# Rotary halves exchanged by transfers between on-chip buffers, with each tile's sum made two tiles later

**Trace summary.** One profiled execution on the slowest core, in us unless ns is written; L12 is line 12 of the kernel. 1 busy time (PEld: TensorE's weight loads), 2 busy tenths in 40 slices (PEclk: granted clock), 3 DMA queues, 4 the chain that ended last, 5 costly groups with the idle time before them and its releaser, 6 DMA issues. The chain is left out here.

```text
span 2577.1 us, 29111 instructions
## 1 busy us (share of the span) xinstructions
PE 2480.2 (96%) x11057; PEld 1897.4 (74%) x11057; DVE 1387.2 (54%) x2469; ACT 924.6 (36%) x1583; POOL 163.7 (6%) x127
## 2 busy tenths in 40 slices
PE   8999999999999999999999999999889988899999
PEld 6666788868888866667888688887556555688887
DVE  5666555455544466665554555544754564655532
ACT  3345322243222233443223422222555553433321
POOL 0000000111110000100001011100000000000000
PEclk9999999999999999999999999999999999999999
DMA  4221233323333412222333233344121211233332
GB/s 146 68 66 58 74 123 119 111 82 122 116 114 128 136 64 66 66 66 74 120 117 115 82 116 122 114 127 135 50 70 50 67 58 37 86 95 98 98 118 87
DMA packets 68362, 242.15 MB, mean 94 GB/s; under 512 B 7638, under 2 KB 8918, under 8 KB 68224
## 3 DMA queue, kind: packets, MB, share of 16 engines
q1 hardware_dynamic: 66240, 234.44, 28.7%
q0 software_dynamic: 832, 3.75, 0.4%
q10 hardware_dynamic: 1152, 2.10, 0.2%
HBM read 238.12 MB, written 2.13 MB: 93 GB/s over the span
## 5 line engine op out<-in xcount | busy, mean ns | idle before, releaser
L482 PE MATMUL bank<-HH,WH 128*128 128x512 f32 x2088 | 869.5, 416 | 32.0 <-DVE HL L1403 24.3
L484 PE MATMUL bank<-HH,WL 128*128 128x512 f32 x2088 | 821.2, 393 | 0.0
L483 PE MATMUL bank<-HL,WH 128*128 128x512 f32 x2088 | 819.9, 393 | 0.0
L1377 DVE TENSOR_TENSOR WL<-WR,WH 128x1024 fp32r<-128x1024 f32 (+2 forms) x401 | 493.0, 1230 | 367.1 <-ACT WH L898 366.9
L898 ACT ACTIVATE WH<-WR 128x1024 fp32r<-128x1024 f32 (+2 forms) x401 | 415.8, 1037 | 647.7 <-PE bank L484 556.0
L482 PEld LDWEIGHTS bank<-HH,WH 128*128 128x128 f32 x2088 | 395.9, 190 | 174.4 <-issue 98.6
L483 PEld LDWEIGHTS bank<-HL,WH 128*128 128x128 f32 x2088 | 396.3, 190 | 88.4 <-issue 15.9
L484 PEld LDWEIGHTS bank<-HH,WL 128*128 128x128 f32 x2088 | 395.1, 189 | 85.1
L482 PE MATMUL bank<-FH,WH 128*128 128x512 f32 x528 | 206.6, 391 | 0.0
L484 PE MATMUL bank<-FH,WL 128*128 128x512 f32 x528 | 205.7, 390 | 0.0
L483 PE MATMUL bank<-FL,WH 128*128 128x512 f32 x528 | 205.5, 389 | 0.0
(11 more groups left out here) (288 smaller groups left out, 2731.9 us busy)
## 6 DMA issues: line engine op xcount, KB each, us to landing
WR<-in_weights SPq DMA_DIRECT2D x433, 512.0 KB, 3.5
WR<-in_weights SPq DMA_DIRECT2D x8, 384.0 KB, 3.0
xT<-in_x SPq DMA_DIRECT2D x8, 256.0 KB, 7.3
out_x<-xT ACTq DMA_DIRECT2D x8, 256.0 KB, 3.8
WINN<-bias_vectors POOLq DMA_DIRECT2D x1, 1824.0 KB, 7.3
STRIP<-bias_vectors POOLq DMA_DIRECT2D x1, 1024.0 KB, 6.9
WR<-in_weights SPq DMA_DIRECT2D x8, 128.0 KB, 2.3
AUX<-in_aux SPq DMA_DIRECT2D x1, 768.0 KB, 9.5
```

The costliest lines, as they stand in the source:

```text
L482: e.matmul(bank, hi, hi_x[:, k0 + k, :], start=first and k == ks[0], stop=False)
L483: e.matmul(bank, hi, lo_x[:, k0 + k, :], start=False, stop=False)
L484: mm = e.matmul(bank, lo, hi_x[:, k0 + k, :], start=False, stop=last and k == ks[-1])
L1377: e.tensor_tensor(m.WL[:, r, k0:k1, :], m.WR[:, r, k0:k1, :], m.WH[:, s, k0:k1, :].bitcast(F32), ALU.subtract).then_inc(*c.up("split_lo", ...
```

**Old kernel.**

| what | value |
|---|---|
| median of 3 runs | 2584.86 us (2580.86 to 2585.41) |
| profiled execution | 2578.88 us, span 2577.1 us |
| TensorE matmul busy | 2480.2 us, 96% of the span |
| VectorE busy | 1387.2 us, 54% |
| ScalarE busy | 924.6 us, 36% |
| GpSimd busy | 163.7 us, 6% |
| HBM traffic | 93 GB/s over the span |

**Computes.**

```python
def partial_rope(t, cos, sin):           # ROT_DIM = 16, HEAD_DIM = 64
    half = ROT_DIM // 2
    x1, x2, rest = tf[..., :half], tf[..., half:ROT_DIM], tf[..., ROT_DIM:]
    return concatenate([x1 * c - x2 * s, x2 * c + x1 * s, rest], axis=-1)

for l in range(2):
    h = rms_norm(x, g_pre_mix[l])
    z = h @ w_in[l]
    q, k, v, cb, cc, cx, ga, gb = jnp.split(z, splits, axis=-1)
    q = partial_rope(q.reshape(b, s, 16, 64), cos, sin)
    k = partial_rope(k.reshape(b, s, 4, 64), cos, sin)
    y_attn = band_attention(q, k, v, attn_sink[l]) @ w_attn_proj[l]
    y_conv = (cb * short_conv(cc * cx, conv_w[l])) @ w_conv_proj[l]
    ...
```

**Change tried.** The matmul with the matrix of signs goes. ScalarE issues four transfers per tile instead, each of 8 partitions of 512 values, that copy the rotary halves from the scaled tile into a buffer with the halves exchanged; the other partitions of that buffer are set to zero by GpSimd once per layer. The signs go into the sines, once, at the start. Scaled tile, cosine product and exchanged tile have two buffers each, in memory that is not yet used at that stage. The sine product and the sum of q tile j are put into tile j + 2, those of the last two into the first tile of the convolution; those of the k tiles go into the first q tile.

```diff
+def rope_slot(name):
+    return name[2] % 2
...
+        self.ROPE = [sb(f"ROPE{i}", [P, 2, S], offset=r0 + (KT * (i + 1) - 2) * S * 4) for i in range(4)]
+        self.raw, self.cosine, self.swap = ([self.ROPE[i][:, x, :] for x in range(2)] for i in range(3))
+        self.rope_sin = self.ROPE[3][:, 0, :]
...
 # TensorE
-    def rotate(*name):
-        take_misc("rot", *name)
-        e.wait_ge(*c.at("rope_raw", *name))
-        e.matmul(m.misc[:, :], m.AUX[:, AUX1["rot"]:AUX1["rot"] + P], m.tmp[0], start=True, stop=True).then_inc(
-            *c.up("rotated", ("rotated", *name)))
...
-        e.wait_ge(*c.at("loaded", "aux1"))
-        later(lambda: rotate("k", l, 0), lambda: rotate("k", l, 1), lambda: turn_v(l, 0))
+        later(lambda: None, lambda: None, lambda: turn_v(l, 0))
         whole(chunk(("v", l, 1), m.HH, m.HL))
         later(lambda: turn_v(l, 1))
         for j in range(KT):
             whole(chunk(("q", l, j), m.HH, m.HL))
-            later(lambda j=j: rotate("q", l, j))
         late()
...
 # ScalarE
+    def exchange(*name):
+        slot, half = rope_slot(name), 8
+        if name[0] == "k":
+            e.wait_ge(*c.at("swap_zero", name[1]))
+        e.wait_ge(*c.at("rope_raw", *name))
+        for h in range(2):
+            for x in range(2):
+                to, of = 64 * h + half * x, 64 * h + half * (1 - x)
+                e.dma_start(m.swap[slot][to:to + half, :], m.raw[slot][of:of + half, :]).then_inc(
+                    *c.up(f"exchanged{slot}", *([("exchanged", *name)] if h and x else []), by=16))
...
         split_hi(first + 4)
+        exchange("k", l, 0)
+        exchange("k", l, 1)
         whole(chunk(("v", l, 1)))
         for j in range(KT):
             whole(chunk(("q", l, j)))
+            later(lambda j=j: exchange("q", l, j))
...
 # VectorE
+    def signed_sine():
+        sine = m.AUX[:, AUX1["sin"]:AUX1["sin"] + S]
+        e.tensor_reduce(m.ST[:, 0:1], m.AUX[:, AUX1["rot"]:AUX1["rot"] + P], AX.X, ALU.add).then_inc(*c.up("rope", ("rot_sign",)))
+        e.wait_ge(*c.at("rot_sign"))
+        e.tensor_scalar(sine, sine, m.ST[:, 0:1], -1.0, ALU.mult, ALU.mult).then_inc(*c.up("rope", ("sine",)))
+        e.wait_ge(*c.at("sine"))
...
     def rope_turned(dst, *name):
-        e.wait_ge(*c.at("rotated", *name))
-        e.tensor_tensor(m.tmp[2], m.misc[:, :], m.AUX[:, S:2 * S], ALU.mult).then_inc(
-            *c.up("rope", ("misc_free", "rot", *name)))
-        e.wait_ge(*c.at("misc_free", "rot", *name))
-        e.tensor_tensor(dst, m.tmp[1], m.tmp[2], ALU.add).then_inc(*c.up("rope", ("roped", *name)))
+        slot = rope_slot(name)
+        if name[2] or name[0] == "q":
+            e.wait_ge(*c.at("roped", *(...)))
+        e.wait_ge(*c.at("exchanged", *name))
+        e.tensor_tensor(m.rope_sin, m.swap[slot], m.AUX[:, S:2 * S], ALU.mult).then_inc(*c.up("rope", ("rope_sin", *name)))
+        e.wait_ge(*c.at("rope_sin", *name))
+        e.tensor_tensor(dst, m.cosine[slot], m.rope_sin, ALU.add).then_inc(*c.up("rope", ("roped", *name)))
...
+        if l == 0:
+            signed_sine()
...
         rope_raw(k_at(0), "k", l, 0)
-        split_lo(first + 4)
         e.wait_ge(*c.at("done", N["v", l, 0]))
         v_raw(l, 0)
-
-        def keys():
-            rope_turned(k_at(0), "k", l, 0)
-            rope_raw(k_at(1), "k", l, 1)
-        later(keys, lambda: rope_turned(k_at(1), "k", l, 1), lambda: v_turned(l, 0))
+        split_lo(first + 4)
+        e.wait_ge(*c.at("done", N["k", l, 1]))
+        rope_raw(k_at(1), "k", l, 1)
+        later(lambda: None, lambda: None, lambda: v_turned(l, 0))
         whole(chunk(("v", l, 1), lambda: v_raw(l, 1)))
-        later(lambda: v_turned(l, 1))
+        later(lambda: v_turned(l, 1), lambda: rope_turned(k_at(0), "k", l, 0), lambda: rope_turned(k_at(1), "k", l, 1))
         for j in range(KT):
             whole(chunk(("q", l, j), lambda j=j: rope_raw(m.ZQ[:, j, :], "q", l, j)))
-            later(lambda j=j: rope_turned(m.ZQ[:, j, :], "q", l, j))
-        late()
+            if j:
+                later(lambda j=j: rope_turned(m.ZQ[:, j - 1, :], "q", l, j - 1))
+        later(lambda: None, lambda: rope_turned(m.ZQ[:, KT - 1, :], "q", l, KT - 1))
...
 # GpSimd
     for l in range(LAYERS):
+        if l:
+            e.wait_ge(*c.at("done", N["down", l - 1, KT - 1, 2]))
+        for x in range(2):
+            e.memset(m.swap[x], 0.0).then_inc(*c.up("swap_zero", *([("swap_zero", l)] if x else [])))
```

More of the change, by code:

```diff
@@ L1405, in write_xl @@
             *c.up("h_lo", ("h", "ffn" if v % 2 else "mix", v // 2, k)))
+    def signed_sine():
[4 more added lines that the diff above has]
+        e.wait_ge(*c.at("sine"))
     def rope_raw(dst, *name):
-        scale = -(64 ** -0.5) if name[0] == "k" else 1.0
-        e.scalar_tensor_tensor(m.tmp[0], bank_of(*name), scale, m.RX, ALU.mult, ALU.mult).then_inc(
+        scale, slot = -(64 ** -0.5) if name[0] == "k" else 1.0, rope_slot(name)
+        e.scalar_tensor_tensor(m.raw[slot], bank_of(*name), scale, m.RX, ALU.mult, ALU.mult).then_inc(
             *c.up("rope", ("rope_raw", *name), ("acc_free", *name)))
         e.wait_ge(*c.at("rope_raw", *name))
-        e.tensor_tensor(m.tmp[1], m.tmp[0], m.AUX[:, 0:S], ALU.mult).then_inc(*c.up("rope", ("rope_cos", *name)))
+        e.tensor_tensor(m.cosine[slot], m.raw[slot], m.AUX[:, 0:S], ALU.mult).then_inc(*c.up("rope", ("rope_cos", *name)))
     def rope_turned(dst, *name):
-        e.wait_ge(*c.at("rotated", *name))
-        e.tensor_tensor(m.tmp[2], m.misc[:, :], m.AUX[:, S:2 * S], ALU.mult).then_inc(
-            *c.up("rope", ("misc_free", "rot", *name)))
-        e.wait_ge(*c.at("misc_free", "rot", *name))
-        e.tensor_tensor(dst, m.tmp[1], m.tmp[2], ALU.add).then_inc(*c.up("rope", ("roped", *name)))
+        slot = rope_slot(name)
+        if name[2] or name[0] == "q":
+            e.wait_ge(*c.at("roped", *(("q", name[1], name[2] - 1) if name[2] and name[0] == "q" else ("k", name[1], 1 - int(name[0] == "k")))))
+        e.wait_ge(*c.at("exchanged", *name))
+        e.tensor_tensor(m.rope_sin, m.swap[slot], m.AUX[:, S:2 * S], ALU.mult).then_inc(*c.up("rope", ("rope_sin", *name)))
+        e.wait_ge(*c.at("rope_sin", *name))
+        e.tensor_tensor(dst, m.cosine[slot], m.rope_sin, ALU.add).then_inc(*c.up("rope", ("roped", *name)))
     def v_raw(l, t):
```

**Predicted.** TensorE, 96% busy, sets the pace: 17.4 us of rotations and 3.5 us of waits leave, 20.9 us at most, less 2 us put back, about 19 us, giving 2566 us, range 2560 to 2573.

**Outcome.** The edit saved 0.76% of the run time.

The changed kernel took 2562.81 us (median of 4 runs, 2561.38 to 2564.26) against 2582.86 us (4 runs, 2578.56 to 2585.41): a ratio of 0.9924, 95% interval 0.9911 to 0.9937. It is 20 us faster. In a second set of runs it took 2563.82 us against 2580.97 us, 0.9929 (0.9917 to 0.9942), 17 us faster. The executions differ in their mean granted TensorE clock, as a share of full speed: at a mean of 0.987 those of the kernel before took 2580.6 to 2581.1 us and those of the changed one 2561.4 to 2561.8, at 0.985 they took 2584.3 to 2585.4 and 2563.1 to 2564.1, so the gain at a like clock is 19 to 21 us. The profiled execution took 2563.87 us.

A forecast was written before the change was run, and what follows sets the result against it.

The forecast's parts named there:

- the 2 us that were put back: Start of the convolution: 1 us per layer lost again, as sine products and sums fall between VectorE's score evictions.
- TensorE no longer makes the rotations: TensorE, q and k tiles: each rotation takes 0.87 us, ten per layer, twenty in all, so 17.4 us leave.
- TensorE's waits for the second key tile and the last q tile: TensorE waits 0.9 us for the scaled tile at two rotations per layer; these go, 3.5 us in two layers.
- Nothing came back at the scores: Convolution start: two tiles' sine product and sum, 0.7 us each, between score evictions; 1 us per layer put back.
- The 1.8 us that the prediction let VectorE save: Convolution start: VectorE has 1.4 us more per layer, against about 1.8 us no longer spent waiting for the last rotation.
- the issues on ScalarE: ScalarE gains four transfer issues per tile, beside one split of 1.1 us; no time was charged for them.
- landings of over 10 us: Slower case: late exchanges hold VectorE's splits, TensorE loses some 3 us in each of twenty tiles, about 2625 us; slower 0.04.
- about one tile of 5.5 us to land: Exchange transfers: about one tile's 5.5 us to land before the product is wanted; 256 KB stores land in 3.8 us.
- The sine preparation: Sine preparation, about 1 us once, falls where TensorE still has matmuls queued.

**Why the prediction was right, and where its steps missed.**

The prediction was 2566 us, from 2584.86 us; measured were 2562.81 us against 2582.86 us, and 2563.82 us against 2580.97 us. The direction and the size held. That the total came so near is in part luck: the 2 us that were put back did not come where they were expected, and a loss of 3.3 us came where none was.

- **The main cause: TensorE no longer makes the rotations.** The prediction priced one at 0.87 us, from the gap that it left between its neighbours, and twenty at 17.4 us. With a matmul of that shape put back after each of the 16 q tiles, and nothing else changed, the kernel took 2576.22 us, 12.4 us more than the changed kernel (13.9 were expected). In the stretch that holds them, from the last matmul of the layer's mean to the first score matmul, each cost 0.91 us; 0.6 to 0.7 us per layer came back in shorter waits at the scores. A rotation takes nearly four of the tile's matmul distances, 0.87 over 0.227 us, a ratio of 3.8, though its operand has the same 128x512 shape. What differs is that its operands are plain 32-bit floats, while the tile's are rounded parts; no run changed the type alone. The Trainium skill, "FP8 and Floating Point Precision", TensorE Precision Notes, says that true FP32 takes four passes through the array. The ratio of 3.8 here is close to that.
- **TensorE's waits for the second key tile and the last q tile went**, as forecast: 0.9 us each, four in all, none is left in the trace after.
- **Nothing came back at the scores: this step failed.** The prediction put back 1 us per layer, since two tiles' sine products and sums would fall between the score evictions. TensorE's wait there was 1.50 us and is 1.50 us, and from the start of the first of four groups of score matmuls to that of the last pass 8.95 us, where 8.92 had passed. Only one of the two pairs falls between their evictions. It runs after the eviction that TensorE waits for and in VectorE's idle time before the next one: the eviction after it starts 1.11 us after its score matmul (93.55 to 94.66 us), against 0.92 us before (102.12 to 103.04). The other pair runs behind the last of these evictions, at 97.55 us. The 1.8 us that the prediction let VectorE save on waiting for the last rotation stand in no row: the trace before has 0.55 us of such a wait.
- **The loss sits elsewhere, in a step put at nothing: the issues on ScalarE.** The prediction set four issues per tile beside one split of 1.1 us, counted them as nothing, and saw a danger only in landings of over 10 us. That holds for the q tiles. For the k tiles eight issues stood ahead of the next weight split; four of them can begin only when the second key tile is scaled, and each holds ScalarE's list 0.63 us. The split came at 40.6 us, and TensorE waited 1.65 us per layer for the scaled v tile. With these issues behind that split both waits were gone, the stretch was 1.84 us shorter in each layer, and the kernel took 2558.96 us. So the 2 us put back stood in the sum for the wrong reason; the wait that came back was 3.3 us.
- **The sum of the trace**, per layer: ten rotations at 0.87 us and two waits of 0.9 us, less the new wait of 1.65 us, are 8.85 us; the stretch from the mean to the first score became 9.4 us shorter. The other 0.55 us lie mostly in the two rotations that had been waited for: around that of the second key tile the matmuls stood 2.43 us apart (37.74 to 40.17) against 0.46, so it cost 1.97 us, 0.2 more than its time and its wait, and that of the last q tile cost as much. Two layers give 18.8 us, between the 20 and 17 us of the two sets; executions at a like granted clock are 19 to 21 us apart.
- **The distance of two tiles is what lets the gain stand.** The prediction gave an exchange about one tile of 5.5 us to land. An exchange can be read 4.0 us after its first issue, and with the sums only one tile on the kernel took 2578.22 us, 14.4 us more: VectorE then waited 2.2 us in every q tile, its round grew to 6.10 us against TensorE's 5.45, and TensorE waited 6 us at the first scores of each layer, behind which its granted clock was 0.50 and these matmuls took 1.65 us in place of 0.92. In the changed kernel the reader starts 7.2 us after the first issue.
- **The sine preparation** (forecast at about 1 us; 0.28 and 0.49 us of VectorE, once) met no wait of TensorE, as forecast.

**What to carry to other kernels.**

A small matmul between large ones costs its full distance on the engine that sets the pace, and the one here, on unrounded 32-bit operands, cost as much as 3.8 of the others; read its price as the gap between its neighbours. A transfer on chip takes such work off the engine if the reader comes late enough: count issue times and landing from the moment that the source is ready, and put the reader further back than that. Look at what stands behind the issues in the issuing engine's list, above all where an issue has to wait for its source: here moving eight of them per layer behind one weight split was worth another 3.7 us of the trace.

**What the runs showed of the hardware that was not expected.**

A transfer of 8 partitions and 16 KB took 0.63 us to issue from ScalarE's queue, four in a row 2.6 us, and what followed in ScalarE's list waited for all of them. An issue may run while the activation ahead of it is still at work: with the k tiles' issues moved back, they begin at 34.48 us, 0.08 us into a split of 1.06 us. The Trainium skill, "Perfetto Trace Analysis", DMA Instruction — HWDGE (DVE, Sync), says that the span which the profiler reports for such an instruction ends when the sequencer is free for the next one, and that the data movement isn't in it. The trace agrees: with the sums only one tile on, the four issues of a q tile end at 52.33 us, and VectorE's wait for the data ends at 53.75 us, 1.4 us later.

A wait of TensorE can cost more than its length. With the sums only one tile on, TensorE waited 6 us at the first scores of each layer, its granted clock fell from 1.00 to 0.50 during that wait, and it was back at 1.00 some microseconds after the matmuls had begun again. That cost another 1.5 us in layer 0 and 2.6 us in layer 1.
